# Half of the output projection inside the attention, and four unsplit fp32 projection pieces between the score groups of a recurrence

**Trace summary.** One profiled execution on the slowest core, in us unless ns is written; L12 is line 12 of the kernel. 1 busy time (PEld: TensorE's weight loads), 2 busy tenths in 40 slices (PEclk: granted clock), 3 DMA queues, 4 the chain that ended last, 5 costly groups with the idle time before them and its releaser, 6 DMA issues.

```text
span 2060.2 us, 29098 instructions
## 1 busy us (share of the span) xinstructions
PE 1823.9 (89%) x10816; PEld 1621.0 (79%) x10816; DVE 1349.6 (66%) x1571; ACT 1050.9 (51%) x1025; POOL 0.2 (0%) x4
## 2 busy tenths in 40 slices
PE   4988699978978899959998899589999999999995
PEld 4887699968866899949888798568888888888884
DVE  3886454446884454445443536578888888888885
ACT  2436234434153333433232543268888888888883
POOL 0000000000000000000000000000000000000000
PEclk9887899988776999979987899789999999999998
DMA  5222145551221255534331043248888888888882
GB/s 209 83 103 103 62 151 188 188 184 68 77 103 42 82 204 183 183 130 165 115 110 62 22 146 131 108 159 318 328 332 318 327 331 317 328 331 318 329 330 109
DMA packets 53563, 379.79 MB, mean 184 GB/s; under 512 B 6080, under 2 KB 6256, under 8 KB 8176
## 3 DMA queue, kind: packets, MB, share of 16 engines
q1 hardware_dynamic: 52096, 374.78, 48.6%
q10 hardware_dynamic: 1392, 3.97, 0.6%
HBM read 377.68 MB, written 1.05 MB: 184 GB/s over the span
## 4 chain that ended last, share of the span: by engine, by line
PE 53%; DVE 8%; ACT 6%; issue 5%; DVEq 0%; ACTq 0%
PE bank L569 14%; PE bank L571 14%; PE bank L570 14%; PE bank L1042 4%; ACT w_hi L1376 3%; DVE expert_r L2260 2%; PE bank L662 2%; PE bank L636 2%; PE bank L648 1%; DVE arena L1444 1%; PE bank L1059 1%; ACT arena L1135 1%; PE bank L620 1%; ACT arena L1145 1%; ACT nat L1108 1%
## 5 line engine op out<-in xcount | busy, mean ns | idle before, releaser
L1444 DVE TENSOR_TENSOR w_lo<-raw,w_hi 128x2048 fp32r<-128x2048 f32 x301 | 687.7, 2291 | 274.6 <-ACT w_hi L1097 224.4
L1097 ACT ACTIVATE w_hi<-raw 128x2048 fp32r<-128x2048 f32 x146 | 279.0, 1911 | 436.9 <-PE bank L571 412.3
L569 PE MATMUL bank<-w_hi,xT_hi 128*128 128x256 f32 (+2 forms) x1104 | 352.3, 319 | 6.8 <-DVE xT_lo L1444 2.9
L571 PE MATMUL bank<-w_lo,xT_hi 128*128 128x256 f32 (+2 forms) x1104 | 347.5, 315 | 0.0
L570 PE MATMUL bank<-w_hi,xT_lo 128*128 128x256 f32 (+2 forms) x1088 | 340.7, 313 | 0.0
L1376 ACT ACTIVATE w_hi<-raw 128x2048 fp32r<-128x2048 f32 x155 | 297.3, 1919 | 83.7 <-PE bank L571 81.2
L569 PE MATMUL bank<-xT_hi,w_hi 128*128 128x256 f32 x968 | 280.2, 290 | 1.5 <-DVE xT_lo L1444 1.4
L570 PE MATMUL bank<-xT_hi,w_lo 128*128 128x256 f32 x968 | 277.5, 287 | 0.0
L571 PE MATMUL bank<-xT_lo,w_hi 128*128 128x256 f32 x968 | 277.1, 286 | 0.0
L569 PEld LDWEIGHTS bank<-w_hi,xT_hi 128*128 128x128 f32 x1104 | 215.7, 195 | 21.0 <-DVE xT_lo L1444 3.8
L571 PEld LDWEIGHTS bank<-w_lo,xT_hi 128*128 128x128 f32 x1104 | 215.1, 195 | 11.7
(11 more groups left out here) (279 smaller groups left out, 2481.3 us busy)
## 6 DMA issues: line engine op xcount, KB each, us to landing
raw<-in_stream SPq DMA_DIRECT2D x301, 1024.0 KB, 4.8
xT<-in_stream SPq DMA_DIRECT2D x52, 1024.0 KB, 4.8
lc<-in_lc ACTq DMA_DIRECT2D x3, 570.5 KB, 3.6
cc<-in_cc SPq DMA_DIRECT2D x1, 1249.0 KB, 8.9
x<-in_x SPq DMA_DIRECT2D x1, 1024.0 KB, 4.9
out<-nat SPq DMA_DIRECT2D x1, 1024.0 KB, 4.0
lrow<-in_lrow ACTq DMA_DIRECT2D x3, 288.0 KB, 4.7
arena<-in_masks SPq DMA_DIRECT2D x1, 512.0 KB, 13.2
```

The source lines that it names most:

```text
L569: pe.matmul(out, stat[0], mov[0], start=first, stop=False)
L571: return pe.matmul(out, stat[0], mov[1], start=False, stop=last)
L1097: act.activation(w_hi[:, s, :], raw[:, s, :], ACT.Copy).then_inc(hi_ready, 1)
L1444: return dve.tensor_tensor(out, a_, b_, op)
```

**Starting point.**

| what | value |
| --- | --- |
| measured, three runs | 2080.64, 2076.35, 2072.52 us |
| profiled execution | 2061.99 us, span 2060.2 us |
| granted TensorE clock, mean | 0.911 |
| TensorE busy | 1823.9 us (89%) |
| VectorE busy | 1349.6 us (66%) |
| ScalarE busy | 1050.9 us (51%) |

**Task.**

```python
def first_block(x, ...):
    for l in range(DEPTH):
        h = rmsnorm(x, attn_norm[l])
        (q, kc, vc, ksl, vsl, kwn, vwn, gts, gq, gk, gv, ga, gr, uv) = split_columns(h @ w_in[l])
        o_nsa = nsa_mixer(q, kc, vc, ksl, vsl, kwn, vwn, gts, ...)
        o_gla = gla_mixer(gq, gk, gv, ga, gr, gla_w_up[l], gla_b_up[l], gla_norm[l])
        o_sg = spatial_gating(uv, sg_ln_g[l], sg_ln_b[l], sg_w[l], sg_b[l])
        x = x + jnp.concatenate([o_nsa, o_gla.astype(x.dtype), o_sg], axis=-1) @ w_out[l]
        h = rmsnorm(x, ffn_norm[l])
        x = x + (jax.nn.silu(h @ w_gate[l]) * (h @ w_up[l])) @ w_down[l]
    return rmsnorm(x, final_norm)

def gla_mixer(...):          # the recurrence; per chunk of the sequence:
        o_inter = jnp.einsum('bhck,bhkv->bhcv', qc * jnp.exp(bcum), state)
        diff = bcum[:, :, :, None, :] - bcum[:, :, None, :, :]
        decay = jnp.exp(jnp.where(causal[None, None, :, :, None], diff, -jnp.inf))
        attn = jnp.einsum('bhik,bhjk,bhijk->bhij', qc, kc, decay)
        o_intra = jnp.einsum('bhij,bhjv->bhiv', attn, vc)
```

**Patch.** The recurrence's scores are made in four groups and a cross group, all four heads at a time in banks 0 to 3, with the head as the inner loop, and VectorE's masked copy takes four heads (128x512) at once. Between the groups stand the four projection pieces, now as plain fp32 matmuls straight from `raw` and `xT` with no split; ScalarE takes their results. The output projection is cut by rows of the weight instead of columns: the half that reads the recurrence and the gating is computed in two pieces inside the attention, the half that reads the attention at the end. Activations for it are split directly out of PSUM. The rotated queries now lie in `nat`, and the keys in place. In the experts' steps the split of the output stands ahead of one weight split.

```diff
+UNSPLIT = (P_Q1, P_SLC, P_WIN, P_CMP)
+SPLIT1 = PIECES1 - len(UNSPLIT)
...
-N_CROSS = TT * 2 * GH
+N_LEVEL = TT * 2
...
+            def rows_unsplit(l, i, name):
+                s = i % SLOTS
+                out = wait_empty(pe, l, name)
+                pe.wait_ge(landed[s], 16 * (l * (PIECES1 // SLOTS) + i // SLOTS + 1))
+                for t in range(TT):
+                    for k in range(KC):
+                        ins = pe.matmul(out[:, t * CW:(t + 1) * CW], xT[:, k, t * P:(t + 1) * P],
+                                        raw[:, s, k * CW:(k + 1) * CW], start=k == 0, stop=k == KC - 1)
+                ins.then_inc(released, 1)
...
+            def out_piece(l, i):
+                kh, half = 1 - i // 2, i % 2
+                w = weights(split_no(l, P_OUT + i), (P_OUT + i) % SLOTS)
+                acts(l, 4 + 2 * (i // 2) + 2)
+                for t in range(TT):
+                    out = wait_empty(pe, l, f"w{i}_{t}")
+                    for k in range(4):
+                        kk = 4 * kh + k
+                        ins = three(out[:, :], (xT_hi[:, kk, t * P:(t + 1) * P], xT_lo[:, kk, t * P:(t + 1) * P]),
+                                    (w[0][:, k * 512:(k + 1) * 512], w[1][:, k * 512:(k + 1) * 512]), k == 0, k == 3)
+                ins.then_inc(released, 1)
...
                 pe.wait_ge(once("decayed_ready"), l + 1)
-                for n in range(N_CROSS):
-                    t, lg, h = n // 8, n // 4 % 2, n % 4
...
-                rows_piece(l, P_Q1, "z6")
-                rows_piece(l, P_SLC, "z7")
+                def level_scores(n):
+                    t, lg = n // 2, n % 2
+                    outs = [wait_empty(pe, l, f"gs{n}_{h}") for h in range(GH)]
+                    for j in range(4 if n < N_LEVEL else 1):
+                        for h in range(GH):
...
+                            ins = pe.matmul(outs[h][:, j * P:(j + 1) * P], k_, q_, start=True, stop=True)
+                            if j == 3 or n == N_LEVEL:
+                                fill(l, f"gs{n}_{h}", ins)
+                level_scores(0)
+                rows_unsplit(l, P_Q1, "z6")
+                level_scores(1)
+                rows_unsplit(l, P_SLC, "z7")
+                level_scores(2)
                 pe.wait_ge(once("sgu_v_ready"), l + 1)
                 out = wait_empty(pe, l, "sgu")
...
                     ins = pe.matmul(out[:, g * P:(g + 1) * P], swm[:, g * P:(g + 1) * P],
                                     z[:, :, Z_V + g * 64:Z_V + g * 64 + 64], start=True, stop=True)
                 fill(l, "sgu", ins)
-                rows_piece(l, P_WIN, "z8")
+                rows_unsplit(l, P_WIN, "z8")
+                level_scores(3)
+                level_scores(4)
+                rows_unsplit(l, P_CMP, "z9")
                 pe.wait_ge(once("gla_scores_ready"), l + 1)
                 out = wait_empty(pe, l, "gla")
...
                             pe.matmul(out[:, oc:oc + DV], AT[:, 2, h * P:(h + 1) * P], v0, start=True, stop=False)
                             ins = pe.matmul(out[:, oc:oc + DV], AT[:, 1, h * P:(h + 1) * P], v1, start=False, stop=True)
                 fill(l, "gla", ins)
-                rows_piece(l, P_CMP, "z9")
                 pe.wait_ge(once("rope_ready"), l + 1)
...
                 prob_transposes(l, 0, 4, Sb)
+                pe.wait_ge(once("late_out_ready"), l + 1)
+                transposes(l, ["oT2", "oT3"], nat[:, :, 512:1024])
                 compress(1)
                 o = out_banks(0)
                 values(l, 0, units[0], pT, o, None, False)
                 scores(l, 2, units[2])
                 prob_transposes(l, 1, 4, Sb)
+                out_piece(l, 0)
                 pe.wait_ge(once("hidden_ready"), l + 1)
                 out = wait_empty(pe, l, "hcT")
...
                             ins = pe.matmul(out[:, oc:oc + CPAD], qT[rows, h // 2, t * P:(t + 1) * P],
                                             kcT[rows, g * CPAD:(g + 1) * CPAD], start=True, stop=True)
                     fill(l, f"cs{par}", ins)
+                out_piece(l, 1)
                 pe.wait_ge(once("cmp_probs_ready"), l + 1)
                 out = wait_empty(pe, l, "cpT")
                 for c in range(4):
...
                     fill(l, f"o2_{t}", ins)
                 pe.wait_ge(once("mixers_ready"), l + 1)
-                transposes(l, [f"oT{g}" for g in range(4)], nat)
-                for i in range(4):
-                    rows_piece(l, P_OUT + i, f"w{i}", after=None if i else 4)
+                transposes(l, ["oT0", "oT1"], nat)
+                out_piece(l, 2)
+                out_piece(l, 3)
...
+            def take_z(l, i, name):
+                wait_piece(act, piece(l, i))
+                src = bank[use_of(l, name)[0]].rearrange("p (t c) -> p t c", t=TT)
+                empty(l, name, act.activation(z[:, :, i * CW:(i + 1) * CW], src, ACT.Copy))
+                wait_emptied(act, l, name)
...
+            def turned_hi(l, names, n0):
+                for n, name in enumerate(names):
+                    g = int(name[2:])
+                    src = wait_filled(act, l, name)
+                    act.activation(xT_hi[:, 2 * g:2 * g + 2, :], src[:, :].rearrange("p (c t) -> p c t", c=2),
+                                   ACT.Copy).then_inc(acts_hi, 1)
...
-                ahead(l, 3)
                 act.wait_ge(once("dist_ready"), l + 1)
                 act.activation(QE, QE, ACT.Exp, scale=-1.0 / TAU).then_inc(once("decay_ready"), 1)
                 act.wait_ge(once("decay_ready"), l + 1)
-                ahead(l, 4)
                 wait_emptied(act, l, "z4")
                 act.activation(z[:, :, Z_U:Z_U + 512], z[:, :, Z_U:Z_U + 512],
                                ACT.Gelu_apprx_tanh).then_inc(once("gelu_ready"), 1)
                 act.wait_ge(once("gelu_ready"), l + 1)
-                ahead(l, 5)
-                ahead(l, 6)
+                take_z(l, 6, "z6")
                 act.wait_ge(once("sgu_var_ready"), l + 1)
                 act.activation(s_rms, mv.rearrange("p (t c) -> p t c", c=2)[:, :, 1], ACT.Sqrt,
                                bias=eps_t[:, 0:1]).then_inc(once("sgu_rms_ready"), 1)
                 act.wait_ge(once("sgu_rms_ready"), l + 1)
+                take_z(l, 7, "z7")
                 ahead(l, 7)
+                take_z(l, 8, "z8")
                 ahead(l, 8)
+                take_z(l, 9, "z9")
...
                     upper_next(h, par, 2)
+                    output_hi(s - 1, s, 3)
                     upper_next(h, par, 3)
-                    output_hi(s - 1, s, 3)
...
+            def turned_lo(l, names, n0):
+                for n, name in enumerate(names):
+                    g = int(name[2:])
+                    dve.wait_ge(acts_hi, l * acts_per_layer + n0 + n + 1)
+                    src = bank[use_of(l, name)[0]][:, :].rearrange("p (c t) -> p c t", c=2)
+                    empty(l, name, tt(xT_lo[:, 2 * g:2 * g + 2, :], src, xT_hi[:, 2 * g:2 * g + 2, :].bitcast(F32),
+                                      ALU.subtract))
+                    wait_emptied(dve, l, name)
+                    dve.sem_inc(acts_ready, 1)
+            def add_out(l, i):
+                wait_piece(dve, piece(l, P_OUT + i))
+                for t in range(TT):
+                    xs_ = x[:, t, (i % 2) * 512:(i % 2) * 512 + 512]
+                    empty(l, f"w{i}_{t}", tt(xs_, bank[use_of(l, f"w{i}_{t}")[0]][:, :], xs_, ALU.add))
+                    wait_emptied(dve, l, f"w{i}_{t}")
...
-                for n in range(N_CROSS):
-                    t, lg, h = n // 8, n // 4 % 2, n % 4
-                    src = wait_filled(dve, l, f"gs{n}")
-                    then(dve.memset(wait_carrier, 0.0))
-                    for j in range(4):
-                        lev = 4 * lg + j
-                        ins = dve.copy_predicated(AT[:, t, h * P:(h + 1) * P], masks[:, lev * P:(lev + 1) * P],
-                                                  src[:, j * P:(j + 1) * P])
-                        if j < 3:
-                            then(ins)
-                    empty(l, f"gs{n}", ins)
-                    wait_emptied(dve, l, f"gs{n}")
-                for h in range(GH):
-                    src = wait_filled(dve, l, f"gs{N_CROSS + h}")
-                    empty(l, f"gs{N_CROSS + h}", dve.tensor_copy(AT[:, 2, h * P:(h + 1) * P], src[:, 0:P]))
-                    wait_emptied(dve, l, f"gs{N_CROSS + h}")
-                for h in range(GH):
-                    wait_emptied(dve, l, f"gs{N_CROSS + h}")
-                dve.sem_inc(once("gla_scores_ready"), 1)
-                low(l, 7)
+                def take_levels(n):
+                    t, lg = n // 2, n % 2
+                    for h in range(GH):
+                        wait_filled(dve, l, f"gs{n}_{h}")
+                    if n == N_LEVEL:
+                        ins = dve.tensor_copy(AT[:, 2, :].rearrange("p (h j) -> p h j", h=GH), banks[:, 0:GH, 0:P])
```

(106 more changed lines are left out.)

137 lines of the change are left out of this document (69 added, 68 removed).

**Outcome.** The changed kernel takes 2014.24 us (median of four runs, 2012.88 to 2015.9) against 2074.43 us for the kernel before (four runs, 2069.34 to 2080.64).

What follows compares the result with a forecast made beforehand. In the two layers no single engine was taken to bound the kernel: VectorE paces scores, TensorE projections, both wait in attention. Scores 9 us and output projection 8 us per layer, 2 x 17 = 34 off 2076, gave 2042 us, range 2020 to 2062.

Steps and rivals of the forecast that it cites:

- the two mechanisms in the layers: Two layers before the experts: masked copies run beside projection pieces, 9 us per layer; output pieces fill attention waits, 8 us.
- moving the output split ahead of one weight split there is worth nothing: Second block, the experts' steps: the block stays as it is, and this reordering gains nothing.
- Scores, forecast 9 us per layer: Recurrence's scores and projection pieces: copies now run beside the pieces, 47 us become 39; 9 us per layer taken.
- 47 us before, which become 39 after: Scores and pieces per layer: 23.4 + 4 x 5.84 = 47 us become 28 of pieces and 11 of scores, 39.
- the 23.4 us: Recurrence's scores before the change: 16 groups of four masked copies on VectorE, 1.46 us each, hold the stage for 23.4 us.
- The score matmuls, estimated at 11 us for 64: Recurrence's scores after the change: 64 matmuls of 128 columns, partly overlapped, estimated at 11 us.
- The price of an unsplit piece, forecast 7.0 us from 0.44 us per matmul: Projection pieces: 3.52 / 8 = 0.44 us per unsplit fp32 matmul, 7.0 us per piece of 16, 1.2 longer.
- VectorE's merged copies, forecast to save 12 us per layer: Recurrence's scores: four heads per copy, 16 copies at 0.68 us take about 11.5 us, 12 less.
- their lighter load on VectorE: Projection pieces: VectorE loses four splits of 2.29 us and four evacuations of 0.68 us per layer.
- Output projection, forecast 8 us per layer: Attention: two of four end pieces move ahead, filling waits of 5.75 and 0.92 us and part of softmax's delays; 8 us.
- The slower side, a low granted clock through the unsplit pieces: Projection pieces: TensorE's clock stays low, each takes 14 us, 56 us more in all, 2098 us; slower given 0.06.

**Why the prediction was wrong.**

The forecast was 34 us less, 2042 us with a range from 2020; the kernel took 2014.24 us, 60 us less. The direction and the two mechanisms in the layers were right; one part of the change was priced at nothing, and the sum for the scores was too small.

**The main cause of the measured gain** is that dense TensorE work now stands where VectorE or ScalarE held TensorE up, in two places of each layer, and that a wait in every step of the experts is gone. In the two layers the four projection pieces stand between the recurrence's score groups, and that stage fell from 63 to 51 us; with all groups ahead of the pieces again and all else kept, it took 66 us and the kernel 2034.8 us. Two pieces of the output projection stand inside the attention; with them at its end the kernel took 2028.3 us. In the experts an expert's output is split ahead of one weight; with that reordering alone on the kernel before it took 2054.7 us instead of 2072.6. These three are 20.6, 14.1 and 17.9 us, 52.6 of the 60. The order of the score matmuls, four heads in turn, is worth something too: with it undone alone the changed kernel took 2025.3 us, 11 more. The four need not add up.

**The step that failed: "moving the output split ahead of one weight split there is worth nothing".** The prediction gave no reason for it. It was worth about 17 us (17.9 by the medians; the router and the experts took 731.2 us instead of 747.9 with it alone, and 733.2 in the changed kernel). In each step of the experts TensorE waited 0.2 us for the low part of the output, and a step took 19.33 us; reordered it takes 18.82 us, and 34 such steps make 17 us. The page shows TensorE at 9 tenths in all slices of the experts but the last; the digit 9 hides a wait of 1% in a loop that fills a third of the time. This is about two thirds of the 26 us that the forecast fell short by.

**Scores, forecast 9 us per layer, measured 12.2 and 12.0.** The mechanism (masked copies beside the pieces) was right. The forecast's sum was 47 us before, which become 39 after; that makes 8, and 9 was taken. By the trace of the first layer, the gating's matmuls left out, it was 51.3 us before (26.6 for the scores, 13.0 for the first two pieces and 5.84 for each of the others) and 38.6 after. So the mis-sized term is the one before: the 2.0 us before the first copy and the cross group at the end were left out of the 23.4 us, and the first of the pieces began at the lower granted clock, which was 0.50 up to 107 us. The 39 us after were right in size by luck. The score matmuls, estimated at 11 us for 64, take 5.1 us with the last group, a wait of 3.8 us was not foreseen, and the last piece took 8.46 us from its start to the next matmul, where the others take 7.0 to 7.1.

**The score matmuls.** The four heads lie in different groups of 32 rows and follow each other in turn. Ordered by head, 16 of them take 2.82 us instead of 1.17, which makes 11.3 for 64, and the kernel takes 2025.3 us. The Trainium skill, page "TensorE: Matmul & The Clock Gate", section on packing small matmuls, states that matmuls with few rows, each in its own row group, run at the same time, and that a weight load overlaps a matmul under way only where the row group differs. The trace agrees, with 2.4 times between the two orders. As the orders differ in their bank too, no run shows how much each of the two does.

**The price of an unsplit piece, forecast 7.0 us from 0.44 us per matmul, measured 7.17, was right by luck.** The 0.44 us came from the attention's last matmuls before the output projection, 3.52 us by 8. Those are four matmuls of two records each, and they ran at a granted clock of 0.55, so one took 0.88 us. At the full clock the same four take 1.97 us, 0.49 each, and 16 in a row take 7.17 us, 0.45 each. Counting records as matmuls and reading them at the lower clock cancelled each other.

**VectorE's merged copies, forecast to save 12 us per layer.** (Sixteen copies at 0.68 us are 10.9, not the 11.5 of the prediction.) They save about that on VectorE: a group of four heads takes 3.02 us where it took four times 1.46. But merging as such is only 0.65 us per group of it; the rest comes from waiting less often, as sixteen single copies with a wait after every fourth take 3.67 us. With the copies so taken apart the kernel took 2012.0 us, no longer than the changed kernel, and the stages 2.1 us more each. Where a piece of 7.17 us stands behind a group, copies of 3.0 or 3.7 us are covered. That copies at the old pace would be covered too is not shown.

**Unsplit pieces.** The prediction took their lighter load on VectorE as support for its 9 us. With the pieces split as before, at the same places, the kernel took 2008.0 us, ratio 0.970 against 0.971: TensorE gets 1.2 us per piece and gives it back in waits (two for the score groups, 6.6 us together, where there was one of 3.8, and one of 1.4 for the spatial gating). Of a plain fp32 matmul the Trainium skill, page "FP8 and Floating Point Precision", section "TensorE Precision Notes", says that it takes four passes through the array. The trace is near it: from a piece's start to the next group's it takes 7.11 us with one fp32 matmul to a product and 5.93 us with three fp32r matmuls, so that one fp32 matmul is 3.6 of the others.

**Output projection, forecast 8 us per layer, measured 7.6 and 10.2.** Right in size and mechanism: TensorE's idle time in the first layer's attention fell from 25.8 to 19.2 us. With both pieces at the end again it was 25.9 us, and the stage was back within 1.1 us of the kernel before. How the gain divides between the two pieces was not run.

**The slower side, a low granted clock through the unsplit pieces, did not come.** The clock of the stage rose from 0.79 to 0.93; with all groups ahead of the pieces again the waits returned, and it was 0.50 through them. Only the last piece, behind the remaining wait of 3.8 us, shows it, with 8.63 us instead of 7.17.

**What to carry to other kernels.**

Look for the stage where two engines take turns, and put independent TensorE work between the turns; once it covers the other engine's share, merging that engine's instructions or taking work off it moves the time little (here copies of 0.65 us more per group, and 9.2 us of splits more per layer, did not make the kernel slower). In a loop that fills a large share of the time, ask for the waits of one step before calling it bound by one engine: a wait of 0.2 us per step, invisible in tenths, was worth about 17 us over 34 steps. Before a price is taken from a row, see how many records an instruction has and at which granted clock it ran. Small matmuls that use 32 rows each belong in turn over the row groups.

**What the hardware showed that was not expected.**

- Sixteen matmuls of 32 rows and 128 columns in fp32 take 1.17 us with four heads in turn and 2.82 us head after head, at the full granted clock (1.00) in both.
- Sixteen masked copies of 128x128 with a wait after every fourth take 3.67 us (0.23 each), four of 128x512 3.02 us; with a wait after each, four of 128x128 take 1.30 us (0.33 each).
- The same instructions in the second block up to its router took from 396.6 us (granted clock 0.90) to 407.0 us (0.87), and the attention stage took 102.9 us with the pieces split again where the changed kernel took 107.9, with 446 matmul records in both. In that run the clock was 0.83 against 0.78. It was 102.9 us in both layers there, and 107.8 to 108.9 us in both layers of the four kernels that have the pieces unsplit and two output pieces inside the attention, so the unsplit pieces may be a cause; what tips the clock there was not found. It is a reason to compare stages, not only medians, where two kernels lie within half a per cent.
